# Averaging product of the two grouped RMSNorms: the two chunks' squares added on VectorE first, the later norm steps one unit later

## The chip, the cores and the metric

The kernel runs on one NeuronCore of a Trainium2 chip, in one launch. The metric is the device time of one execution in microseconds.

## The reference

One layer of a hybrid decoder for 256 tokens of width 1024, in float32: RMSNorm, one large input projection, three token mixers side by side (forgetting attention, Mamba-2 SSD, mLSTM), gated branch projections, an output projection, a residual, and then a mixture of 64 experts and a final RMSNorm. The change touches the group norm at the end of the SSD mixer and of the mLSTM mixer, each over 4 groups (heads here) of 256 channels:

```
def _group_rmsnorm(x, w, n_groups):
    shp = x.shape
    xg = x.reshape(shp[:-1] + (n_groups, shp[-1] // n_groups)).astype(jnp.float32)
    y = xg * lax.rsqrt(jnp.mean(xg * xg, axis=-1, keepdims=True) + RMS_EPS)
    return (y.reshape(shp) * w.astype(jnp.float32)).astype(x.dtype)
```

## The kernel before

Activations lie transposed: channels on the 128 partitions (8 chunks of 128), the 256 tokens along the row. The dense stage is a list `UNITS` of projection units, which `plan` writes out: each is a set of TensorE matmuls into a PSUM bank. Weights come in blocks of 1 MB into a ring of three slots. SyncE issues the load of a block when the units that read the slot's last block have finished (semaphore `proj`). Each weight is split into a high and a low part: ScalarE writes the high part (line 1172), VectorE the low one (line 1424, two instructions of half a block, called `block_low` here), and a product is then three matmuls (lines 794, 795 and 796). The block that the next pair of units needs is split at the first unit of the block before it.

Towards the end of the list come 24 gate units (numbered 0 to 23 here, 12 matmuls each, and one for the bias in every second pair), 24 branch units (0 to 23; they read the three mixers' outputs) and the output units. Two neighbouring units share a block. ScalarE takes tanh of a finished gate (line 1244). VectorE multiplies a finished branch product with its gate (line 1643) and so frees its bank.

The mixers' own steps ride along: `stages` writes a table `follow` that says behind which unit each step stands, and every engine walks the units in order and, at the end of each, the steps of its row. So the program order of all engines is written out by hand, and an engine that waits in one step holds up everything behind it. The first norm (k = 0, of SSD) stands from gate unit 0 on, the second (k = 1, of mLSTM) from gate unit 22 on, running into the branch units. A norm takes its four heads as two pairs, the second pair two units behind the first. Per head:

- `norm_sq`, ScalarE, line 1318: squares of the head's two chunks into two of the four `work` rows 6 to 9
- `norm_ms`, TensorE, line 960: two products with a constant matrix 1/256, summed in PSUM, so that every partition holds the mean square; it takes two matmul instructions per float32 product
- `norm_rt`, ScalarE, line 1326: the root. The function needs another table than tanh and exp (`ACT_TABLE_LOAD`)
- `norm_y`, VectorE, lines 1743 to 1754: a reciprocal of 128x256 and then the scaling of both chunks (two more instructions in the second norm)

The PSUM banks and the `work` rows alternate by head, so `norm_ms` of a pair waits for the roots of the pair before, and `norm_sq` of the second pair for the first pair's `norm_ms`. Between them stand the mLSTM's steps: `ml_a` (gate unit 1; scores on TensorE, line 972, masking on VectorE, exp on ScalarE), `ml_w` (gate unit 2, VectorE, lines 1774 to 1783), `ml_b` (gate unit 4, transposes, line 980) and `ml_c` (gate unit 5, line 992), which uses the norm's PSUM banks and so waits for all four roots. These repeat every 5 units for the 4 heads of the mLSTM. `y_split` of the second norm's result stands at branch unit 6. The lines of the table:

```
for pair in range(2):
    for lag, step in enumerate(("norm_sq", "norm_ms", "norm_rt")):
        follow[u0 + 2 * pair + lag] += [(step, 4 * k + 2 * pair + i) for i in range(2)]
    for i in range(2):
        follow[u0 + 3 * pair + 2 + i] += [("norm_y", 4 * k + 2 * pair + i)]
```

After the dense stage comes a short router stage and then the expert stage, in which 2 MB expert weights stream in until the end.

Of the kernel before, what the change touches and what calls it, by code (L numbers as in the profile page):

```python
# [9 lines left out]
ALU = mybir.AluOpType  # L10
# [57 lines left out]
def stages(units):  # L68

    first = {}  # L70
    for u, unit in enumerate(units):
        first.setdefault(unit[0], u)
    follow = [[] for _ in units]

    follow[1].append(("scales", 0))
    follow[4].append(("params", 0))
    for t in range(2):
        follow[3 + 2 * t].append(("scaled", t))
    follow[9].append(("small", 0))
    follow[12].append(("sums", 0))  # L80
    follow[16].append(("rows", 0))

    u0 = first["z"]
    for pair in range(8):
        for lag, k in enumerate(("fox_a", "fox_p", "fox_b", "fox_c")):
            follow[u0 + 2 * pair + lag].append((k, pair))

    u0 = first["mq"] + 3
    for s in range(20):
        if s < 4:  # L90
            follow[u0 + s] += [("ssd_x", 2 * s), ("ssd_x", 2 * s + 1), ("ssd_cb", s)]
        if 0 <= s - 1 < 16:
            follow[u0 + s] += [("ssd_a", s - 1)]
        if 0 <= s - 2 < 16:
            follow[u0 + s] += [("ssd_w", s - 2)]
        if 0 <= s - 4 < 16 and s % 2:
            follow[u0 + s] += [("ssd_c", s // 2 - 2)]

    def norm(k, u0):

        for pair in range(2):
            for lag, step in enumerate(("norm_sq", "norm_ms", "norm_rt")):
                follow[u0 + 2 * pair + lag] += [(step, 4 * k + 2 * pair + i) for i in range(2)]
            for i in range(2):
                follow[u0 + 3 * pair + 2 + i] += [("norm_y", 4 * k + 2 * pair + i)]

    norm(0, first["g"])
    for h in range(4):
        u = first["g"] + 1 + 5 * h
        for lag, step in ((0, "ml_a"), (1, "ml_w"), (3, "ml_b"), (4, "ml_c")):  # L110
            follow[u + lag] += [(step, h)]
    norm(1, first["g"] + 22)

    for b, s in enumerate((18, 20, 30)):
        follow[first["g"] + s] += [("y_split", b)]
    return follow, first


def build_trunk(nc, x, norm1_w, w_in, att_f_bias, ssd_conv_w, ssd_conv_b, ssd_dt_bias, ssd_a_log, ssd_d,
# [4 lines left out]
    T = x.shape[1]  # L124
# [23 lines left out]
    with ctx:  # L148
# [9 lines left out]
        def sem(name):  # L158
            return ctx.enter_context(nc.semaphore(name))
# [147 lines left out]
        OB = bank[6:8]  # L307
# [78 lines left out]
        ssd_out = sem("ssd_out")  # L386
        ssd_y = sem("ssd_y")
        nrm_sq = sem("nrm_sq")
        nrm_ms = sem("nrm_ms")
        nrm_rt = sem("nrm_rt")  # L390
        nrm_y = sem("nrm_y")
# [5 lines left out]
        ml_pt = sem("ml_pt")  # L397
        ml_out = sem("ml_out")
        ml_y = sem("ml_y")
        g_ready = sem("g_ready")  # L400
        u_ready = sem("u_ready")
        r_v = sem("r_v")
        wrt_ready = sem("wrt_ready")
# [325 lines left out]
        def _(pe):  # L729
# [68 lines left out]
            for u, (kind, n, part, chunk, half) in enumerate(UNITS):  # L798
# [46 lines left out]
                for stage, h in FOLLOW[u]:  # L845
# [105 lines left out]
                            pe.matmul(o[64 * i:64 * i + 64, P:T], xdt[:, 1, 128 * h + 64 * i:128 * h + 64 * i + 64],  # L951
                                      w2[i][:, T:384], start=False, stop=True).then_inc(ssd_out, 1)
                    elif stage == "norm_ms":
                        pe.wait_ge(nrm_sq, h + 1)
                        if h >= 2:
                            pe.wait_ge(nrm_rt, h - 1)
                        if h % 4 == 0:
                            pe.wait_ge(*((ssd_y, 16), (ml_y, 8))[h // 4])
                        for i in range(2):
                            mm = pe.matmul(OB[h % 2][:, 0:T], mean[:, :], work[:, 6 + 2 * (h % 2) + i, 0:T],  # L960
                                           start=(i == 0), stop=(i == 1))
                        mm.then_inc(nrm_ms, 1)
                    elif stage == "ml_a":
                        if h == 0:
                            pe.wait_ge(*FREED[max(u for u, unit in enumerate(UNITS) if unit[0] == "mv")])
# [438 lines left out]
        def _(dve):  # L1404
# [194 lines left out]
            for u, (kind, n, part, chunk, half) in enumerate(UNITS):  # L1599
# [60 lines left out]
                for stage, h in FOLLOW[u]:  # L1660
# [67 lines left out]
                    elif stage == "ssd_c":  # L1728
# [4 lines left out]
                        if h == 0:  # L1733
# [3 lines left out]
                        dve.wait_ge(ssd_y, 2 * c + 1)  # L1737
                        dve.scalar_tensor_tensor(yT[1][:, c, :], yT[1][:, c, :], 0.5, zu[:, c, :], ALU.mult, ALU.mult)\
                            .then_inc(ssd_y, 1)
                    elif stage == "norm_y":  # L1740
                        k, g = divmod(h, 4)
                        dve.wait_ge(nrm_rt, h + 1)
# [210 lines left out]
```

## Time and profile before

| what | value |
|---|---|
| median of 3 runs | 1389.51 us (1388.76 to 1390.32) |
| profiled execution, its own time | 1393.72 us |
| its span (first to last instruction) | 1392.0 us |
| TensorE matmuls busy | 1124.8 us, 81% of the span |
| VectorE busy | 541.5 us, 39% |
| ScalarE busy | 341.6 us, 25% |
| DMA | 471.85 MB, mean 339 GB/s |
| mean granted TensorE clock | 0.913 of full |

The shares are means over two very different parts. Up to about 475 us the dense stage runs, from then on the expert stage. How a timeline row is read: start, length, engine, line, operation, output and input tile with shapes, how many instructions are merged, and in brackets how long the engine had been idle before and what ended that. The start of a matmul is exact, its end is modelled, so ends of TensorE are taken from the starts of what follows.

### The profile page before, as it was taken

Reading aid. Unit: us, or ns where it says so; the run is one execution under the profiler, and the core shown is the slowest. Engines: PE = TensorE matmul, PEld = TensorE weight load, DVE = VectorE, ACT = ScalarE, POOL = GpSimd, SP = SyncE. Lnnn points to the kernel's source line nnn. Section 1 sums busy time; section 2 is a strip of 40 time slices with the busy share of each in tenths; the row PEclk is TensorE's granted clock in tenths of the full one; section 3 lists DMA queues with packets and bytes.
Section 4 is the critical chain, followed back from the end, with each engine's and each line's share of the span. In section 5 each row is a group of like instructions: output and inputs, shape, how many; then the busy total and the mean of one; then the engine's idle time right before and its main releaser. Section 6 shows DMA issues by size and latency. Waiting matters only on the chain.

```text
span 1392.0 us, 26560 instructions
## 1 busy us (share of the span) xinstructions
PE 1124.8 (81%) x11197; PEld 805.5 (58%) x11197; DVE 541.5 (39%) x1259; ACT 341.6 (25%) x655; POOL 21.3 (2%) x54
## 2 busy tenths in 40 slices
PE   8999999999999887877677776777766777766665
PEld 6999999888888764544344443344433444434342
DVE  6667768976696642212211112111122111221112
ACT  5555656764643310000000000000000000000001
POOL 6000000000000000000000000000000000000000
PEclk9999999999999999988888899888988898988997
DMA  7555334445588789999999999999999999999995
GB/s 221 162 182 182 122 122 152 152 134 198 170 297 296 310 351 424 428 428 428 429 428 429 429 429 427 428 429 429 428 429 429 429 428 428 428 429 428 427 425 238
DMA packets 89374, 471.85 MB, mean 339 GB/s; under 512 B 10409, under 2 KB 43317, under 8 KB 65761
## 3 DMA queue, kind: packets, MB, share of 16 engines
q1 hardware_dynamic: 83264, 470.30, 83.8%
q10 hardware_dynamic: 5504, 0.50, 0.3%
q8 instruction: 45, 0.74, 0.2%
q0 software_dynamic: 544, 0.17, 0.2%
q14 instruction: 17, 0.13, 0.0%
HBM read 469.91 MB, written 1.05 MB: 338 GB/s over the span
## 4 chain that ended last, share of the span: by engine, by line
PE 49%; DMA 44%; DVE 2%; ACT 2%; issue 1%; SPq 1%; DVEq 0%; ACTq 0%
DMA ybuf<-in_w_up 25%; DMA ring<-in_w_up 19%; PE bank L1043 10%; PE acc L794 9%; PE acc L795 9%; PE acc L796 9%; PE bank L1015 3%; PE bank L1067 2%; PE acc L1077 1%; DMA ring<-in_w_out 1%; PE bank L960 1%; SPq L628 0%; SPq L570 0%; PE acc L890 0%; DVE ring_parts L1424 0%
## 5 line engine op out<-in xcount | busy, mean ns | idle before, releaser
L1875 DVE SCALAR_TENSOR_TENSOR tmpu<-acc,bank 128x128 f32<-128x128 f32 x63 | 18.1, 288 | 642.0 <-ACT acc L1363 642.0
L1043 PE MATMUL bank<-ring,acc 128*32 128x256 f32 x1312 | 188.0, 452 | 44.7 <-DMA ybuf<-in_w_up 38.7
L1043 PE MATMUL bank<-ybuf,acc 128*32 128x256 f32 x1344 | 198.9, 456 | 1.6 <-issue 1.6
L1424 DVE TENSOR_TENSOR ring_parts<-ring,ring_parts 128x1024 fp32r<-128x1024 f32 x136 | 160.3, 1220 | 44.8 <-ACT ring_parts L1172 44.8
L794 PE MATMUL acc<-hbuf_parts,ring_parts 128*128 128x256 f32 x512 | 148.2, 289 | 0.0
L1172 ACT ACTIVATE ring_parts<-ring 128x1024 fp32r<-128x1024 f32 x136 | 135.9, 1050 | 45.3 <-DMA ring<-in_w_branch 30.2
L1361 ACT ACTIVATE zu<-bank 128x256 f32<-128x256 f32 x63 | 24.2, 384 | 500.6 <-PE bank L1043 500.6
L795 PE MATMUL acc<-hbuf_parts,ring_parts 128*128 128x256 f32 x512 | 145.4, 284 | 0.0
L796 PE MATMUL acc<-hbuf_parts,ring_parts 128*128 128x256 f32 x512 | 145.3, 284 | 0.0
L1043 PE MATMUL bank<-hbuf,acc 128*32 128x256 f32 x672 | 100.1, 459 | 45.7 <-DMA ybuf<-in_w_up 43.7
L1043 PEld LDWEIGHTS bank<-ring,acc 128*32 128x32 f32 x1312 | 81.8, 125 | 92.1 <-issue 70.1
L1043 PE MATMUL bank<-gbuf,acc 128*32 128x256 f32 x672 | 97.0, 448 | 40.3 <-DMA ring<-in_w_up 40.3
L1015 PEld LDWEIGHTS bank<-tmpu,work 128*128 128x128 f32 x992 | 113.2, 192 | 13.6 <-issue 13.6
L1015 PE MATMUL bank<-tmpu,work 128*128 128x64 f32 x992 | 117.2, 276 | 0.0
L794 PEld LDWEIGHTS acc<-hbuf_parts,ring_parts 128*128 128x128 f32 x512 | 98.6, 193 | 3.8 <-issue 2.7
L795 PEld LDWEIGHTS acc<-hbuf_parts,ring_parts 128*128 128x128 f32 x512 | 98.8, 193 | 0.0
L796 PEld LDWEIGHTS acc<-hbuf_parts,ring_parts 128*128 128x128 f32 x512 | 98.7, 193 | 0.0
L1043 PEld LDWEIGHTS bank<-hbuf,acc 128*32 128x32 f32 x672 | 44.1, 127 | 94.1 <-issue 73.0
L1077 PE MATMUL acc<-zu,work 32*128 32x256 f32 x1008 | 73.1, 404 | 31.2 <-ACT zu L1366 31.2
L1043 PEld LDWEIGHTS bank<-gbuf,acc 128*32 128x32 f32 x672 | 43.9, 124 | 86.7 <-issue 66.8
L1043 PEld LDWEIGHTS bank<-ybuf,acc 128*32 128x32 f32 x1344 | 85.5, 126 | 2.6 <-issue 2.1
L1077 PEld LDWEIGHTS acc<-zu,work 32*128 32x128 f32 x1008 | 46.0, 186 | 66.5 <-ACT zu L1366 65.0
(392 smaller groups left out, 1600.5 us busy)
## 6 DMA issues: line engine op xcount, KB each, us to landing
ybuf<-in_w_up SPq DMA_DIRECT2D x41, 2048.0 KB, 37.8
ring<-in_w_in SPq DMA_DIRECT2D x51, 1024.0 KB, 5.2
mbuf<-in_w_down SPq DMA_DIRECT2D x21, 2048.0 KB, 35.5
ring<-in_w_gate SPq DMA_DIRECT2D x20, 2048.0 KB, 33.4
ring<-in_w_up SPq DMA_DIRECT2D x20, 2048.0 KB, 37.8
ring<-in_w_down SPq DMA_DIRECT2D x20, 2048.0 KB, 36.0
hbuf<-in_w_gate SPq DMA_DIRECT2D x20, 2048.0 KB, 33.4
ybuf<-in_w_down SPq DMA_DIRECT2D x20, 2048.0 KB, 36.1
```

Source lines behind the costliest of these rows:

```text
L794: pe.matmul(to, ah, bh, start=start, stop=False)
L795: pe.matmul(to, ah, bl, start=False, stop=False)
L796: return pe.matmul(to, al, bh, start=False, stop=stop)
L960: mm = pe.matmul(OB[h % 2][:, 0:T], mean[:, :], work[:, 6 + 2 * (h % 2) + i, 0:T], start=(i == 0), stop=(i == 1))
L1015: mm = pe.matmul(GAB[:, 64 * c:64 * c + 64], h2p[:, t, c, :], pick[:, t, :], start=(t == 0), stop=(t == NT - 1))
L1043: mm = pe.matmul(GUB[32 * g:32 * g + 32, T * j:T * j + T], xg[:, c, 32 * j:32 * j + 32], w, start=(c == 0), stop=(c == KC - 1))
L1067: mm = pe.matmul(dn[32 * g:32 * g + 32, :], a, wd_s[b][:, c, T * g:T * g + T], start=(c == 0), stop=(c == HC - 1))
L1077: mm = pe.matmul(ACCB[g][:, T * t:T * t + T], comb[r, j, P * t:P * t + P], ysb[r, j, :], start=False, stop=True, skip_group_check=True)
L1172: act.activation(ring_parts[:, n % RING, 1, c, :], ring[:, n % RING, 0, c, :], ACT.Copy)\
L1361: act.activation(gus[:, j, :], GUB[:, T * j:T * j + T], ACT.Copy).then_inc(gu_copied, 1)
L1424: dve.tensor_tensor(ring_parts[:, n % RING, 0, c, :], ring[:, n % RING, 0, c, :], ring_parts[:, n % RING, 1, c, :].bitcast(F32), ALU.subtr ...
L1875: dve.scalar_tensor_tensor(gt1[:, j, :, :], tht[:, j, :, :], 1.0, tr[:, :, 0:64], ALU.add, ALU.mult)\
```

## The change

Between `norm_sq` and `norm_ms` comes a new step `norm_sum` on VectorE, which adds the second chunk's squares to the first's in place (128x256, float32, both in `work`). `norm_ms` then is one product in place of two and waits for the new semaphore `nrm_sum`. In the table the new step takes the place behind which `norm_ms` stood, and `norm_ms`, `norm_rt` and `norm_y` stand one unit later. A semaphore that nothing used is gone.

```diff
     def norm(k, u0):
         for pair in range(2):
-            for lag, step in enumerate(("norm_sq", "norm_ms", "norm_rt")):
+            for lag, step in enumerate(("norm_sq", "norm_sum", "norm_ms", "norm_rt")):
                 follow[u0 + 2 * pair + lag] += [(step, 4 * k + 2 * pair + i) for i in range(2)]
             for i in range(2):
-                follow[u0 + 3 * pair + 2 + i] += [("norm_y", 4 * k + 2 * pair + i)]
+                follow[u0 + 3 * pair + 3 + i] += [("norm_y", 4 * k + 2 * pair + i)]
...
                     elif stage == "norm_ms":
-                        pe.wait_ge(nrm_sq, h + 1)
+                        pe.wait_ge(nrm_sum, h + 1)
...
-                        for i in range(2):
-                            mm = pe.matmul(OB[h % 2][:, 0:T], mean[:, :], work[:, 6 + 2 * (h % 2) + i, 0:T],
-                                           start=(i == 0), stop=(i == 1))
-                        mm.then_inc(nrm_ms, 1)
+                        pe.matmul(OB[h % 2][:, 0:T], mean[:, :], work[:, 6 + 2 * (h % 2), 0:T], start=True, stop=True)\
+                            .then_inc(nrm_ms, 1)
...
+                    elif stage == "norm_sum":
+                        dve.wait_ge(nrm_sq, h + 1)
+                        sq = work[:, 6 + 2 * (h % 2):8 + 2 * (h % 2), 0:T]
+                        dve.tensor_tensor(sq[:, 0, :], sq[:, 0, :], sq[:, 1, :], ALU.add).then_inc(nrm_sum, 1)
```

The program order of VectorE at the first norm, before: from the `norm_y` of head 0 (reciprocal and two scalings) over `ml_w` (lines 1774 to 1783) to the reciprocal of head 1.

```order
L1743 RECIPROCAL acc<-acc 128x256
L1748 SCALAR_TENSOR_TENSOR ybuf<-ybuf,pc,acc 128x256 x2
L1774 ISA work,mls<-work,acc 128x256
L1774 ISA mls 128x1
L1776 ISA work,mls<-work,acc 128x128
L1776 ISA mls 128x1
L1779 SCALAR_TENSOR_TENSOR mls<-mls 128x2
L1780 TENSOR_TENSOR mls<-mls 128x2
L1781 RECIPROCAL mls<-mls 128x2
L1782 TENSOR_SCALAR work<-work,mls 128x256
L1783 TENSOR_SCALAR work<-work,mls 128x128
L1743 RECIPROCAL acc<-acc 128x256
```

And now, from inside `ml_w` to the reciprocal of head 1 (the line numbers have shifted: 1776 to 1785 are `ml_w`, 1745 is the reciprocal, 1741 the new add, 1422 is `block_low`):

```order
L1778 ISA work,mls<-work,acc 128x128
L1778 ISA mls 128x1
L1781 SCALAR_TENSOR_TENSOR mls<-mls 128x2
L1782 TENSOR_TENSOR mls<-mls 128x2
L1783 RECIPROCAL mls<-mls 128x2
L1784 TENSOR_SCALAR work<-work,mls 128x256
L1785 TENSOR_SCALAR work<-work,mls 128x128
L1745 RECIPROCAL acc<-acc 128x256
L1750 SCALAR_TENSOR_TENSOR ybuf<-ybuf,pc,acc 128x256 x2
L1741 TENSOR_TENSOR work<-work 128x256 x2
L1422 TENSOR_TENSOR ring_parts<-ring,ring_parts 128x1024 x2
L1745 RECIPROCAL acc<-acc 128x256
```

`ml_w` now stands ahead of the `norm_y` of head 0, and the adds of heads 2 and 3 stand right behind it, ahead of a `block_low`.

VectorE at the second norm, before: from the `block_low` of branch unit 4 (the block of branch units 6 and 7) over the `norm_y` of head 3 to the `block_low` of branch unit 6 (the block of branch units 8 and 9).

```order
L1424 TENSOR_TENSOR ring_parts<-ring,ring_parts 128x1024 x2
L1743 RECIPROCAL thb<-thb 128x256
L1751 SCALAR_TENSOR_TENSOR ybuf<-ybuf,pc,thb 128x256
L1753 SCALAR_TENSOR_TENSOR ybuf<-mbuf,ybuf 128x256
L1751 SCALAR_TENSOR_TENSOR ybuf<-ybuf,pc,thb 128x256
L1753 SCALAR_TENSOR_TENSOR ybuf<-mbuf,ybuf 128x256
L1424 TENSOR_TENSOR ring_parts<-ring,ring_parts 128x1024 x2
L1643 SCALAR_TENSOR_TENSOR zu<-gbuf,acc 128x512
```

And now, between the same two `block_low` (1755 is the second scaling of a chunk, 1753 the first):

```order
L1422 TENSOR_TENSOR ring_parts<-ring,ring_parts 128x1024 x2
L1745 RECIPROCAL acc<-acc 128x256
L1753 SCALAR_TENSOR_TENSOR ybuf<-ybuf,pc,acc 128x256
L1755 SCALAR_TENSOR_TENSOR ybuf<-mbuf,ybuf 128x256
L1753 SCALAR_TENSOR_TENSOR ybuf<-ybuf,pc,acc 128x256
L1755 SCALAR_TENSOR_TENSOR ybuf<-mbuf,ybuf 128x256
L1745 RECIPROCAL thb<-thb 128x256
L1753 SCALAR_TENSOR_TENSOR ybuf<-ybuf,pc,thb 128x256
L1755 SCALAR_TENSOR_TENSOR ybuf<-mbuf,ybuf 128x256
L1753 SCALAR_TENSOR_TENSOR ybuf<-ybuf,pc,thb 128x256
L1755 SCALAR_TENSOR_TENSOR ybuf<-mbuf,ybuf 128x256
L1422 TENSOR_TENSOR ring_parts<-ring,ring_parts 128x1024 x2
```

The `norm_y` of head 2 has moved behind the first `block_low`, so that two of them, heads 2 and 3, stand between it and the next.

ScalarE at the first norm, before: from the tanh of the first finished gate (line 1244) to the high part of a block (line 1172) and the roots of the second pair.

```order
L1244 ACTIVATE gbuf<-acc 128x512
L1326 ACT_TABLE_LOAD
L1326 ACTIVATE acc<-bank,eps 128x256 x2
L1318 ACTIVATE work<-ybuf 128x2x256 x2
L1244 ACT_TABLE_LOAD
L1244 ACTIVATE gbuf<-acc 128x512
L1172 ACTIVATE ring_parts<-ring 128x1024 x2
L1326 ACT_TABLE_LOAD
L1326 ACTIVATE acc<-bank,eps 128x256
L1326 ACTIVATE thb<-bank,eps 128x256
```

And now (1242 is the tanh, 1316 the squares, 1324 the root, 1170 the high part, 1336 the copy of `ml_b`):

```order
L1242 ACTIVATE gbuf<-acc 128x512
L1316 ACTIVATE work<-ybuf 128x2x256 x2
L1242 ACTIVATE gbuf<-acc 128x512
L1324 ACT_TABLE_LOAD
L1324 ACTIVATE acc<-bank,eps 128x256 x2
L1170 ACTIVATE ring_parts<-ring 128x1024 x2
L1336 ACTIVATE work<-bank 128x384
L1324 ACTIVATE acc<-bank,eps 128x256
L1324 ACTIVATE thb<-bank,eps 128x256
L1170 ACTIVATE ring_parts<-ring 128x1024 x2
```

The squares of the second pair moved ahead of the second tanh, the first pair's roots behind it, and between the two pairs of roots no other function stands any more.

## Rows read from the trace of the kernel before

**Rows 1.** The page, part 2 (granted clock, DMA share) and part 4 (chain that ended last).
```profile
PEclk9999999999999999988888899888988898988997
DMA  7555334445588789999999999999999999999995
...
PE 49%; DMA 44%; DVE 2%; ACT 2%; issue 1%; SPq 1%; DVEq 0%; ACTq 0%
```

**Rows 2.** The chain from 270 to 460 us in order of time: start us, us, what.
```profile
291.79 1.73 PE bank L960 x8
...
397.80 0.47 PE acc L794
...
442.84 7.61 DMA ring<-in_w_out
```

**Rows 3.** TensorE at the first norm and (379.19) the second: start us, us, engine, line, operation.
```profile
302.06 1.99 PE L960 MATMUL bank<-work,mean 128*128 128x256 f32 x8 [1.65 <-ACT work L1318]
...
307.10 0.48 PE L820 MATMUL acc<-bias_rows,bias_of 128*128 128x512 f32 x1
...
310.16 0.59 PE L992 MATMUL bank<-work,ybuf 128*128 128x256 f32 x2
...
379.19 1.89 PE L960 MATMUL bank<-work,mean 128*128 128x256 f32 x8
```

**Rows 4.** ScalarE's timeline at the first norm, and (from 372.20) at the second.
```profile
298.76 0.58 ACT L1244 ACTIVATE gbuf<-acc 128x512 f32<-128x512 f32 x1
299.36 1.28 ACT L1326 ACT_TABLE_LOAD   x1
300.65 0.84 ACT L1326 ACTIVATE acc<-bank,eps 128x256 f32<-128x256 f32 x2
301.38 1.15 ACT L1318 ACTIVATE work<-ybuf 128x512 f32<-128x512 f32 x2
...
372.20 0.60 ACT L1244 ACTIVATE mbuf<-acc 128x512 f32<-128x512 f32 x1 [1.08 <-PE acc L796]
372.70 2.00 ACT L1172 ACTIVATE ring_parts<-ring 128x1024 fp32r<-128x1024 f32 x2
```

**Rows 5.** VectorE's timeline at the first norm.
```profile
301.16 1.75 DVE L1743 RECIPROCAL acc<-acc 128x256 f32<-128x256 f32 x1 [0.86 <-ACT acc L1326]
...
303.74 0.42 DVE L1774 CUSTOM_DVE_ANT_0 work<-work,acc 128x256 f32<-128x256 f32 x1
```

**Rows 6.** VectorE's timeline at the second norm.
```profile
376.52 1.75 DVE L1743 RECIPROCAL acc<-acc 128x256 f32<-128x256 f32 x1 [0.38 <-ACT acc L1326]
...
379.68 0.42 DVE L1753 SCALAR_TENSOR_TENSOR ybuf<-mbuf,ybuf 128x256 f32<-128x256 f32 x1
...
383.52 2.35 DVE L1424 TENSOR_TENSOR ring_parts<-ring,ring_parts 128x1024 fp32r<-128x1024 f32 x2
385.79 1.46 DVE L1643 SCALAR_TENSOR_TENSOR zu<-gbuf,acc 128x512 f32<-128x512 f32 x2
...
396.44 2.35 DVE L1424 TENSOR_TENSOR ring_parts<-ring,ring_parts 128x1024 fp32r<-128x1024 f32 x2
```

**Rows 7.** Stretches: busy us of each engine, granted clock (PEclk), DMA share.
```profile
300.20:302.00 1.80, 0.21 (x1) 0.00 (x0) 0.94 (x2) 1.79 (x5) 0.00 (x0) 1.00 0.30 30
587.00:590.40 3.40, 2.31 (x26) 2.04 (x29) 0.57 (x2) 0.28 (x1) 0.00 (x0) 1.00 1.03 439
590.60:593.80 3.20, 2.83 (x28) 1.06 (x20) 0.00 (x0) 0.32 (x1) 0.00 (x0) 0.50 1.01 430
604.30:607.50 3.20, 0.13 (x4) 0.00 (x0) 2.35 (x4) 0.00 (x0) 0.00 (x0) 1.00 1.02 435
607.70:614.30 6.60, 5.87 (x56) 2.78 (x60) 0.00 (x0) 0.00 (x0) 0.00 (x0) 0.50 1.02 434
460.00:470.00 10.00, 10.00 (x59) 8.45 (x58) 3.92 (x13) 3.27 (x4) 0.00 (x0) 1.00 0.43 183
381.00:391.00 10.00, 10.00 (x46) 8.27 (x45) 9.70 (x15) 2.49 (x3) 0.00 (x0) 1.00 0.91 314
```

More of the change, by code:

```diff
@@ L388, in build_trunk @@
         nrm_sq = sem("nrm_sq")
+        nrm_sum = sem("nrm_sum")
         nrm_ms = sem("nrm_ms")
@@ L399, in build_trunk @@
         ml_y = sem("ml_y")
-        g_ready = sem("g_ready")
         u_ready = sem("u_ready")
```

## The prediction

> **What bounds the kernel now.** Two regimes have to be told apart, and the shares of the whole span do not do it, so I read the page's slices and chain first [rows 1]. The granted clock is full in every slice of the dense stage, up to about 475 us, and the DMA share is low there; from about 500 us on the DMA share is 9 to the end. So the end is set by a stream of expert weights that no edit here touches, but which begins only when the dense stage lets it: at 460 to 470 us TensorE is busy for 10.00 of 10.00 us, and the DMA engines for 0.43 [rows 7]. A shift of TensorE in the dense stage therefore passes to the end one for one. Read second was the chain from 270 to 460 us [rows 2]. It stays on TensorE over both norms, goes through the averaging products of line 960, and also shows the one DMA, of 7.61 us at 442.84 us, whose start TensorE's progress sets. What TensorE gains or waits near 300 and 380 us is the change's price.
>
> Read third were the timelines at the norms. TensorE waits once, 1.65 us ahead of the second pair's products at 302.06 us, for ScalarE's squares [rows 3]. ScalarE is late there because it takes the first pair's roots, with their table load, ahead of those squares [rows 4]. At the second norm VectorE goes through long pieces of work without a break [rows 6].
>
> **The products removed.** The 32 instructions of line 960 become 16. A group of 8 takes 1.73 us (at 291.79 us), so each pair of heads saves half of that, 0.87 us, and four pairs save 3.46 us [rows 2]. All of it is on the path.
>
> **The adds.** Eight instructions of 128x256 on VectorE. The trace has none of them; the nearest row is a scaling of the same size, 0.42 us [rows 6]. Bounds: 0.2 us, half of that, should it be an easier form, and 0.84 us, twice that, should its two large operands be read one after the other. I take 0.42 us, as a scaling by `mbuf` also reads two large operands. Two in a row cost some 0.8 us of VectorE; at the bounds 0.4 us more or less for each pair. What counts is not this price but where they stand, since TensorE now waits for VectorE.
>
> **Table loads.** Two rows fewer on ScalarE, 1.28 us each [rows 4]. The first norm's roots are no longer parted by a tanh. I cost this at nothing by itself: ScalarE's earlier or later finish is counted where someone waits for it.
>
> **The first norm, worked out.** The first pair's products cost 0.87 us less, so gate unit 3, which ended at 302.06 - 1.65 = 300.4 us by the modelled end (its last matmul's pace gives about 300.25 us), now gives way at 299.4 us. The squares of heads 2 and 3 stand ahead of the second tanh and are there early: the old wait goes. Late next is VectorE. ScalarE takes the tanh of unit 3 at 299.5 us (0.58 us), the table load (1.28 us), and has the first root at 301.85 us (0.84 us for two); VectorE begins `norm_y` of head 0 at about 302.0 us [rows 4, 5]. That takes 303.74 - 301.16 = 2.58 us, and only behind it stand the adds of heads 2 and 3: the first is done at 302.0 + 2.58 + 0.42 = 305.0 us. TensorE has finished gate unit 4 (a bias and 12 matmuls, 3.06 us, as from 307.10 to 310.16 us [rows 3]) at 302.45 us and idles for 2.55 us. Before, from the end of the wait to gate unit 5 it was 307.10 - 302.06 = 5.04 us, for the products, unit 4 and the transposes; without the unit and half the products that is 5.04 - 3.06 - 0.87 = 1.1 us, so gate unit 5 starts at 306.15 us. Sum so far: -0.95 us, in place of -0.87 - 0.87 - 1.65 = -3.4 us, had nothing come up in place of the old wait. `ml_c`, one unit on, needs the last root; by the same chain ScalarE has it at about 307.7 us, and TensorE comes there at 309.2 us: no wait.
>
> **The second norm, worked out.** TensorE comes 0.95 us earlier. ScalarE's tanh of 372.20 us moves to 371.3 us, the high part (2.00 us) ends at 373.8 us, and the second pair's squares, now ahead of the roots, wait for the first pair's products (one branch unit of 12 matmuls later, 2.72 us, as 46 matmuls, those cut at its edges among them, fill 10.00 us [rows 7], done for head 0 at about 374.3 us). Squares 1.15 us, table load 1.28 us, first root 0.45 us and the hand-overs: VectorE's `norm_y` of head 0 starts at 377.4 us, 0.9 us later than the 376.52 us of before [rows 4, 6]. In this norm it takes (383.52 - 376.52) / 2 = 3.5 us, so it ends at 380.9 us and the first add behind it is there at 381.3 us. TensorE, which began these products at 379.19 us [rows 3], now comes there at 379.19 - 0.95 - 0.87 + 2.72 = 380.1 us and waits 1.2 us. Behind them it is 381.3 - 379.19 - 2.72 - 0.87 = -1.5 us against before, -1.4 us with the restart.
>
> Then comes the place that decides. On VectorE follow from 381.6 us, with nothing to wait for: a `block_low` 2.3 us, a gate product 0.65, `norm_y` of head 1 3.5, a gate product 0.65, a `block_low` 2.3, and then, as the order shows, `norm_y` of heads 2 and 3 with 3.5 us each, 16.4 us in all, to 398.0 us; less 0.1 us where neighbours overlap it is 397.9 us [rows 6]. The next `block_low` is the low part of the block that branch unit 8 reads. Before it began at 396.44 us, and half its 2.35 us, 1.2 us, are what TensorE needs; it started at 397.80 us, its own end of branch unit 7 [rows 2, 6]. Now `block_low` begins at 397.9 us and branch unit 8 starts at 399.1 us. TensorE, ready at 397.7 - 1.4 = 396.3 us, waits 2.8 us. Sum: 399.1 - 397.80 = **+1.3 us**, whatever was saved ahead of it: the 3.46 us and the old wait are all spent, since VectorE is the engine that this end hangs on. No later wait gives it back: TensorE is without a gap from there.
>
> **The clock.** After the old idle of 1.8 us the granted clock stayed full (1.00 in that stretch, and 9 in the slices that follow) [rows 1, 7]. After a stretch of 3.2 us in which TensorE was busy for 0.13 us, the next 6.6 us ran at 0.50, and after 3.4 us with 2.31 us of small products, 3.2 us ran at 0.50 [rows 7]. Level 0.50 is 1.2 GHz in place of 2.4 GHz and, where TensorE is the bound, costs half its stretch: 1.6 us for the shorter, 3.3 us for the longer. The two long new waits of 2.55 and 2.8 us lie between an idle that did not lower the clock and one that did. Bounds for each: 0 and 3.3 us; I take one of the two to cost 1.6 us, the price of the nearest stretch, since each is nearer to the upper row than to the lower but a fall of the clock depends on how the wait lies to the engine's other work.
>
> The Trainium skill (TensorE: Matmul & The Clock Gate, section What's actually happening) says that throttled is the default state and that activity releases it, in two levels only, which speaks against a change that trades work for idle time; the trace agrees on the two levels (0.50 and 1.00 [rows 7]). By the row of 1.8 us alone the change would be +1.3 us, by the rule, taken to throttle at both waits, +4.5 us.
>
> **Sum.** -0.95 us up to gate unit 5, -1.4 us up to branch unit 8, +1.3 us from there (the one that passes on), +1.6 us for the clock: together +2.9 us. On the profiled execution, 1393.72 us, that is 1396.6 us; its own time lies 4.2 us above the median of the runs, so on the median, 1389.51 us, it is **1392.4 us**. What a measurement of this kernel can tell from no change is about 0.2%, 2.8 us.
>
> **Rivals.**
> 1. *The waits come, the clock holds.* For it: 1.8 us did nothing. 1389.5 + 1.3 = 1390.8 us. Chance 0.20.
> 2. *The clock falls at both waits.* For it: both are of a length. 1389.5 + 1.3 + 3.2 = 1394.0 us. Chance 0.23.
> 3. *Only the second norm's queue is shorter than worked out*, so that the `block_low` for branch unit 8 is there by 396.4 us (any saving of over 2.7 us in VectorE's 20 us from 377.4 us, as with shorter reciprocals, or a root that comes much earlier). Then -1.4 us stays: 1388.1 us. Against it: the pieces are measured ones of 1.75 and 2.35 us. Chance 0.10.
> 4. *Faster: VectorE is early in both norms.* If the first adds too are there when TensorE comes (by 302.45 us, which needs the first root 2.55 us sooner), the gain is the whole 3.46 us and the old wait of 1.65 to 1.8 us: 1389.5 - 3.46 - 1.7 = 1384.3 us. It decides from the point where `norm_y` of head 0 begins ahead of 299.5 us; ScalarE's table load is in the way. Chance 0.07.
>
> That the change doesn't do what it says is shut out by the order: half of line 960's rows are gone, and the adds stand there.
>
> **How the numbers follow.** The forecast, one fall of the clock, has 0.40. The range takes in rivals 1 and 2 with the unknown of 0.4 us each way on VectorE's pieces, and reaches down to rival 3, up by another 1 us for a longer stretch at the half level: 1388.4 to 1395.0 us. Slower by over 0.2% means over 1392.3 us: all of rival 2 and over half of the forecast, 0.47. Faster by over 0.2% is rival 4 and a little of rival 3, 0.08. The rest, 0.45, is the same.
>
> **What would show it.** Right: 16 records of line 960; a wait of about 2.5 us ahead of those at 305.0 us, ended by VectorE (`work`); branch unit 8 at about 399 us behind a VectorE wait of about 2.8 us; a stretch at 0.50 behind one of them; and the expert stage the same, only shifted. Wrong: no wait at 396 to 399 us; the adds at much over 0.6 us; or a DMA named as what ends these waits.

## The result and the profile after

The changed kernel is slower: 1395.88 us median of 5 runs (1392.52 to 1399.49) against 1389.73 us (1388.76 to 1390.32), a ratio of 1.0038 with a 95% interval of 1.0024 to 1.0052. Timed once more on another occasion (e1 below) it stood at 1.0028, 1.0013 to 1.0042. Both are slower beyond their intervals, and 3.3 to 5.8 us is what the two have in common. The time itself lies 0.9 us above the range that was forecast.

The execution profiled after took 1394.3 us, the second shortest of the five, with a span of 1392.5 us. TensorE's timeline, the three places at which it waits (start us, us, engine, line, operation, and in brackets the idle time and what ended it), and behind the third the fourth and fifth matmul of branch unit 8:

```profile
305.40 1.33 PE L959 MATMUL bank<-work,mean 128*128 128x256 f32 x4 [2.53 <-DVE work L1741]
...
383.52 1.13 PE L959 MATMUL bank<-work,mean 128*128 128x256 f32 x4 [1.13 <-DVE work L1741]
...
401.32 0.47 PE L794 MATMUL acc<-ring_parts,ybuf_parts 128*128 128x512 f32 x1 [3.02 <-DVE ring_parts L1422]
...
402.34 0.63 PE L794 MATMUL acc<-ring_parts,ybuf_parts 128*128 128x512 f32 x1
402.77 0.63 PE L795 MATMUL acc<-ring_parts,ybuf_parts 128*128 128x512 f32 x1
```

The old wait for ScalarE [rows 3] is gone, and three for VectorE have come: 2.53 us ahead of gate unit 5, 1.13 us ahead of branch unit 3 and 3.02 us ahead of branch unit 8. The first two are ended by the add of line 1741, the third by `block_low`. The last two rows show something else: the matmuls start 0.43 us apart, where they had 0.23 us by the 46 in 10 us of [rows 7], those cut at both edges left out of the count.

VectorE's timeline, first at the first norm and then in the stretch up to branch unit 8:

```profile
302.35 1.75 DVE L1745 RECIPROCAL acc<-acc 128x256 f32<-128x256 f32 x1 [1.76 <-ACT acc L1324]
304.13 0.88 DVE L1750 SCALAR_TENSOR_TENSOR ybuf<-ybuf,pc,acc 128x256 f32<-128x256 f32 x2
304.93 0.75 DVE L1741 TENSOR_TENSOR work<-work 128x256 f32<-128x256 f32 x2
...
379.54 1.75 DVE L1745 RECIPROCAL acc<-acc 128x256 f32<-128x256 f32 x1 [2.25 <-ACT acc L1324]
...
383.05 0.75 DVE L1741 TENSOR_TENSOR work<-work 128x256 f32<-128x256 f32 x2
...
392.96 1.75 DVE L1745 RECIPROCAL acc<-acc 128x256 f32<-128x256 f32 x1
...
396.46 1.74 DVE L1745 RECIPROCAL thb<-thb 128x256 f32<-128x256 f32 x1
...
399.95 2.35 DVE L1422 TENSOR_TENSOR ring_parts<-ring,ring_parts 128x1024 fp32r<-128x1024 f32 x2
```

The two adds together take 0.75 us; they are late only because they stand behind `norm_y` of head 0, which starts at 302.35 and 379.54 us. The reciprocals at 392.96 and 396.46 us are `norm_y` of heads 2 and 3, and the `block_low` that branch unit 8 needs follows at 399.95 us, where it began at 396.44 us [rows 6].

The stretches of the three waits and of what follows (busy us of PE, PEld, DVE, ACT, POOL; granted clock; DMA share; GB/s), and after them the stretch in which the output units begin:

```profile
302.50:305.40 2.90, 0.38 (x2) 0.00 (x0) 2.86 (x5) 2.07 (x3) 0.00 (x0) 1.00 0.64 250
306.30:309.50 3.20, 3.20 (x11) 2.52 (x10) 3.20 (x3) 2.09 (x5) 0.00 (x0) 0.50 0.00 0
...
398.30:401.30 3.00, 0.00 (x1) 0.01 (x1) 2.93 (x6) 1.17 (x1) 0.00 (x0) 1.00 0.56 170
402.00:405.00 3.00, 3.00 (x9) 2.35 (x8) 3.00 (x3) 3.00 (x5) 0.00 (x0) 0.50 1.02 382
440.00:460.00 20.00, 19.96 (x94) 16.21 (x93) 12.97 (x16) 7.68 (x10) 0.00 (x0) 1.00 0.88 312
```

Behind the first and the third wait the clock is granted at 0.50 for the next stretch, as behind the idle stretches of [rows 7]. Of 440 to 460 us TensorE is busy for 19.96 us. In the kernel before the same stretch held idle time:

```profile
440.00:460.00 20.00, 18.89 (x91) 15.15 (x90) 14.29 (x17) 8.76 (x13) 0.00 (x0) 1.00 0.88 321
```

Its 1.1 us of idle time are two waits for VectorE:

```profile
443.24 0.66 PE L783 MATMUL bank<-ident,zu 128*128 128x128 f32 x4 [0.44 <-DVE zu L1648]
454.58 0.66 PE L748 MATMUL acc<-ident,xs 128*128 128x128 f32 x4 [0.67 <-DVE xs L1652]
```

The chain leads to the second from the load of an output block that took 7.61 us [rows 2]. Neither wait is in the trace after, so 1.1 us of the delay does not show at the end. That a later TensorE does away with them is likely but not shown: in e2 below, which is late too, the second is there again with 0.67 us.

How much of the delay the dense stage had at its end can be read from two rows of ScalarE that stand in both traces: a high part shortly ahead of the first norm, and the third of the four squares of the residual, shortly ahead of the router stage. Before, then after:

```profile
279.88 1.99 ACT L1172 ACTIVATE ring_parts<-ring 128x1024 fp32r<-128x1024 f32 x2
...
465.14 0.64 ACT L1345 ACTIVATE thb<-xs 128x512 f32<-128x512 f32 x1 [6.60 <-DVE xs L1652]
```
```profile
280.17 1.99 ACT L1170 ACTIVATE ring_parts<-ring 128x1024 fp32r<-128x1024 f32 x2
...
468.78 0.63 ACT L1343 ACTIVATE thb<-xs 128x512 f32<-128x512 f32 x1 [5.78 <-DVE xs L1650]
```

From one to the other it is 185.26 us before and 188.61 us after: **+3.35 us** within the stretch that the change touches. The same difference is given for each experiment below as its dense shift. It is free of what varies from run to run ahead of 280 us and in the expert stage, but it is one execution, while the medians are of many. Counted from the same high part, branch unit 8 starts at 397.80 - 279.88 = 117.9 us before [rows 2] and at 401.32 - 280.17 = 121.15 us after, 3.2 us later. Nearly the whole delay is thus there already, and what the second fall of the clock adds behind it is about what the missing idle time takes off.

### The profile page after: what moved, and what is told of

Same layout as the page of the kernel before. It is cut to its first block, busy times and chain, and to the rows that moved or that the text cites. A ratio compares the mean times of both kernels' runs of the same rounds, so it can differ in the third digit from the quotient of the medians.

```text
span 1392.5 us, 26534 instructions
## 1 busy us (share of the span) xinstructions
PE 1119.9 (80%) x11181; PEld 802.2 (58%) x11181; DVE 544.2 (39%) x1267; ACT 338.4 (24%) x653; POOL 21.0 (2%) x54
## 4 chain that ended last, share of the span: by engine, by line
PE 47%; DMA 44%; DVE 4%; SPq 2%; ACT 2%; issue 1%; ACTq 0%; DVEq 0%
DMA ybuf<-in_w_up 24%; DMA ring<-in_w_up 17%; PE bank L1041 10%; PE acc L794 9%; PE acc L796 8%; PE acc L795 8%; PE bank L1013 3%; PE bank L1065 2%; DMA ring<-in_w_down 2%; PE acc L1075 1%; SPq L628 1%; DVE ring_parts L1422 1%; DVE acc L1745 0%; DMA ring<-in_w_in 0%; SPq L570 0%
```

## The experiments

Theory Q, formed from these rows: VectorE's order makes the three waits, the adds' own time is of no account, and the clock falls behind the longer waits. All runs are timed against the kernel before on the same chip.

| run | median us | ratio to before, 95% interval | dense shift us |
|---|---|---|---|
| e1 changed kernel again | 1393.53 | 1.0028 (1.0013 to 1.0042) | +3.5 |
| e2 move only | 1392.15 | 1.0018 (1.0006 to 1.0029) | +1.9 |
| e3 adds first | 1390.52 | 1.0006 (0.9995 to 1.0017) | +0.4 |
| e4 waits filled | 1391.63 | 1.0014 (1.0004 to 1.0023) | +0.7 |
| e5 adds first, late `norm_y` | 1384.73 | 0.9965 (0.9951 to 0.9979) | -5.8 |
| e6 the same with two products | 1388.48 | 0.9986 (0.9976 to 0.9996) | -2.5 |
| e7 one product, no adds | 1405.77 | 1.0111 (1.0095 to 1.0126) | +1.0 |
| e8 adds at the old places | 1404.58 | 1.0109 (1.0092 to 1.0126) | +12.0 |
| e9 late `norm_y` alone | 1388.75 | 0.9994 (0.9985 to 1.0004) | -2.1 |
| e10 adds first, wait filled by 16 | 1395.04 | 1.0031 (1.0018 to 1.0044) | -1.3 |
| e11 adds first, wait filled by 12 | 1388.11 | 0.9986 (0.9976 to 0.9997) | -2.1 |

The kernel before stood at 1389.46 us beside e1 to e4, 1389.77 beside e5 to e8, 1390.65 beside e9 and e10 and 1390.32 beside e11; its single runs lay between 1386.7 and 1394.9 us.

**e1: the changed kernel again.**

> The changed kernel once more, to see its spread. In its trace the dense stage ended 3.4 us later than before, while the median lay 6.1 us higher with a spread of 7 us. Theory Q (VectorE's queue makes TensorE wait at gate unit 5, at branch unit 3 and at branch unit 8, and the clock falls behind the first and the last): median 1393.0 to 1396.5 us, the dense stage 3 to 4 us later in this trace too. Rival E (something in the expert stage is slower as well): median at or over 1396 us, and a shift there that grows past the dense stage's.

1393.53 us, and a dense shift of +3.5 us. The waits are of the same lengths to 0.01 us (2.53, 1.13 and 3.03 us), and the clock falls behind the first and the third again (0.56 on average from 308 to 311 us and 0.50 from 404 to 407 us). Rival E has no support: the median is 4.1 us over before, and the dense stage accounts for 3.5 us of it.

**e2: the move without the adds.** Against the changed kernel:

```
-                        pe.wait_ge(nrm_sum, h + 1)
+                        pe.wait_ge(nrm_sq, h + 1)
...
+                        for i in range(2):
+                            mm = pe.matmul(OB[h % 2][:, 0:T], mean[:, :], work[:, 6 + 2 * (h % 2) + i, 0:T],
+                                           start=(i == 0), stop=(i == 1))
+                        mm.then_inc(nrm_ms, 1)
...
-                    elif stage == "norm_sum":
```

> The order of the changed kernel without its adds, with two products per head: the norm steps one unit later and nothing else. Theory Q: no wait for VectorE at either pair of products, since nothing of VectorE stands ahead of them; what is left is the wait of branch unit 8 behind norm_y of heads 2 and 3, about 2 us, and at most one fall of the clock. 1390.3 to 1392.5 us. Rival M (the move alone is the loss): 1395 us or more. Rival S (the adds are the loss, the move costs nothing): 1389 us or less, with no wait at branch unit 8.

1392.15 us, as theory Q had it. TensorE's timeline and two stretches:

```profile
397.10 0.47 PE L793 MATMUL acc<-ring_parts,ybuf_parts 128*128 128x512 f32 x1 [2.87 <-DVE ring_parts L1423]
```
```profile
393.90:397.10 3.20, 0.34 (x2) 0.03 (x1) 3.10 (x7) 1.18 (x1) 0.00 (x0) 1.00 0.60 154
398.00:401.00 3.00, 3.00 (x9) 2.33 (x8) 3.00 (x4) 3.00 (x4) 0.00 (x0) 0.50 1.03 378
```

The one wait left is that of branch unit 8. It is 2.87 us, not 2, and the clock falls behind it. The move alone thus costs 2.7 us of the median and 1.9 us of the dense stage, though it also takes away the old wait of 1.65 us, more than half of e1's 4.1 us.

**e3: the adds ahead of `norm_y`.**

```
     def norm(k, u0):
         for pair in range(2):
...
-            for i in range(2):
-                follow[u0 + 3 * pair + 3 + i] += [("norm_y", 4 * k + 2 * pair + i)]
...
     norm(0, first["g"])
+    for h in range(4):
+        follow[first["g"] + (3, 4, 6, 7)[h]] += [("norm_y", h)]
```

and the same behind the second norm, so that the steps keep their units and only change places within one.

> The changed kernel with the adds of heads 2 and 3 placed ahead of norm_y of head 0 in both norms. Theory Q: the waits ahead of gate unit 5 and branch unit 3 go, and with the first the first fall of the clock; the wait ahead of branch unit 8 stays, at 3 us or more since TensorE is there earlier; the dense stage ends 1.4 us earlier than before the change, less one fall of 1.6 us: 1388.3 to 1390.5 us. Rival S (the adds themselves cost, wherever they stand): 1393 us or more.

1390.52 us, at the upper end of what was expected and 3.0 us under e1. The first two waits are gone. That of branch unit 8 is longer, since TensorE comes earlier, and so is the stretch at the half level:

```profile
396.24 0.76 PE L796 MATMUL acc<-ring_parts,ybuf_parts 128*128 128x512 f32 x1 [3.62 <-DVE ring_parts L1424]
```
```profile
395.60:402.20 6.60, 5.96 (x14) 4.74 (x15) 6.60 (x7) 5.15 (x5) 0.00 (x0) 0.50 0.68 249
402.40:406.00 3.60, 3.60 (x18) 2.95 (x16) 2.77 (x3) 0.00 (x0) 0.00 (x0) 1.00 0.01 4
```

Branch unit 8 does start 1.4 us sooner than in the kernel before, counted from the same high part (at 279.70 us here: 116.5 us against 117.9 us). That the dense stage still ends 0.4 us later is the work of this one longer fall, which e11 prices below.

**e4: the waits filled.** Idle products ahead of each wait, on constants and into a bank that nothing needs then:

```
                     elif stage == "norm_ms":
+                        if h in (2, 6):
+                            pe.wait_ge(nrm_rt, h - 1)
+                            for _ in range({2: 12, 6: 5}[h]):
+                                pe.matmul(OB[0][:, 0:P], mean[:, :], ident[:, :], start=True, stop=True)
                         pe.wait_ge(nrm_sum, h + 1)
```

and 13 more, behind a wait for the last root, ahead of branch unit 8.

> The changed kernel with 30 idle products of 128x128 on TensorE, results never used, in the three waits (12 ahead of gate unit 5, 5 ahead of branch unit 3, 13 ahead of branch unit 8), sized to end before what is waited for. Theory C (each fall of the clock costs 1.6 us): the units start at the same times behind the waits, the clock stays full, and the time is 3.2 us under that of the changed kernel, about 1392 us. Rival W (the waits alone cost, the half level is hidden): the same as the changed kernel, within 1 us.

1391.63 us, and the dense shift falls from +3.35 and +3.5 to +0.7 us:

```profile
304.50:307.00 2.50, 2.50 (x25) 2.50 (x23) 2.46 (x5) 1.77 (x2) 0.00 (x0) 1.00 0.54 210
307.00:315.00 8.00, 8.00 (x41) 6.73 (x40) 7.74 (x11) 4.39 (x6) 0.00 (x0) 1.00 0.30 97
398.30:401.30 3.00, 2.96 (x27) 2.77 (x25) 2.93 (x6) 1.10 (x1) 0.00 (x0) 1.00 0.60 147
401.40:409.00 7.60, 7.60 (x33) 6.04 (x34) 7.60 (x7) 4.50 (x5) 0.00 (x0) 1.00 0.65 224
```

```profile
307.11 1.13 PE L967 MATMUL bank<-work,mean 128*128 128x256 f32 x4
...
401.38 0.47 PE L794 MATMUL acc<-ring_parts,ybuf_parts 128*128 128x512 f32 x1
```

TensorE now works through both stretches, and the clock is 1.00 behind them. Counted from the same high part, at 281.87 us here, the products ahead of gate unit 5 start where they did (25.2 us behind it in all three traces). Branch unit 8 starts at 119.5 us, 1.6 us sooner than in the changed kernel: the first fall had made VectorE late too, and that delay reached branch unit 8. In all, the two falls are worth 2.7 us of the dense stage, against 3.2 us expected: 1.6 us for the first and 1.1 us behind branch unit 8. Beside e1 the median fell by 1.9 us only; the run-to-run spread is larger than what is missing.

**e5: adds first, and `norm_y` of heads 2 and 3 late.** In the second norm they stand at branch units 6 and 9, `y_split` at 10:

```
+    for h in range(4):
+        follow[first["g"] + 22 + (3, 4, 8, 11)[h]] += [("norm_y", 4 + h)]
...
-    for b, s in enumerate((18, 20, 30)):
+    for b, s in enumerate((18, 20, 34)):
```

> The changed kernel with the adds ahead of norm_y of head 0 and, in the second norm, norm_y of heads 2 and 3 at branch units 6 and 9 in place of 4 and 5, y_split behind them at branch unit 10. Theory Q: all three waits and both falls go, so the 3.46 us of products and the old wait of 1.65 us come out at last: 4.5 to 5 us under the kernel before, about 1385 us. Rival E (a shift of the dense stage is eaten by the expert stage or its loads): within 2 us of the kernel before, with the dense stage 4.5 us earlier in the trace.

1384.73 us, 0.9965 of the kernel before: 5.0 us faster and the best of all versions run. The row of 180 us over both norms shows TensorE without a wait of note; the same row of the kernel before has it busy for 177.13 us:

```profile
280.00:460.00 180.00, 179.29 (x852) 148.41 (x851) 137.76 (x221) 89.41 (x122) 0.00 (x0) 1.00 0.68 239
```

So 2.2 us of idle time are gone, not only the old wait of 1.65 us, and with the 3.46 us of products that is close to the dense shift of -5.8 us.

**e6: this order, without the adds and with two products.** The edits of e5 and e2 together.

> The same order as e5_late with the two products per head of before and no adds: what of that gain is the order alone. Theory Q: no waits, the old wait of 1.65 us gone, no products saved: 1387.5 to 1388.5 us, and so 3 to 3.5 us over e5_late. Rival O (the halved products are worth nothing, the order is all): the same as e5_late within 1 us.

1388.48 us. The order alone brings 1.3 us against the kernel before, and halving the products, once nothing waits for the adds, 1388.48 - 1384.73 = 3.75 us, against 3.46 us worked out from the row of 1.73 us (the dense shifts differ by 3.3 us).

**e7: one product and no adds**, the changed kernel without its `norm_sum` step. It leaves the second chunk's squares out of the mean.

> The changed kernel's order with one product per head and no adds: it leaves the second chunk's squares out of the mean. Against the changed kernel it takes away the 8 adds alone. Theory Q: as e3_adds_first, since only what stands ahead of the adds made them late: no wait at gate unit 5 and branch unit 3, a wait of 3 us or more at branch unit 8 with the clock falling behind it, 1389 to 1391 us. Rival S (the adds' own 0.4 us each matter): over 1.5 us less than e3_adds_first.

Neither expectation can be read from its time, which was badly chosen as a measure: another mean gives other values to the router, and the expert stage took up one expert more. Two rows of the costliest groups, of before and of this run, with the number of instructions behind the x:

```profile
L1875 DVE SCALAR_TENSOR_TENSOR tmpu<-acc,bank 128x128 f32<-128x128 f32 x63 | 18.1, 288 | 642.0 <-ACT acc L1363 642.0
```
```profile
L1872 DVE SCALAR_TENSOR_TENSOR tmpu<-acc,bank 128x128 f32<-128x128 f32 x64 | 18.4, 288 | 655.4 <-ACT acc L1360 655.4
```

Its dense stage can be read: no wait at gate unit 5 or branch unit 3, a gap of 4 us at branch unit 8 with the half level behind it, and a shift of +1.0 us where e3 had +0.4 us. Taking the adds away gives nothing that e3 had not: their own time costs nothing that is seen.

**e8: the adds without the move.**

```
-            for lag, step in enumerate(("norm_sq", "norm_sum", "norm_ms", "norm_rt")):
+            for lag, step in ((0, "norm_sq"), (1, "norm_sum"), (1, "norm_ms"), (2, "norm_rt")):
...
-                follow[u0 + 3 * pair + 3 + i] += [("norm_y", 4 * k + 2 * pair + i)]
+                follow[u0 + 3 * pair + 2 + i] += [("norm_y", 4 * k + 2 * pair + i)]
```

> The adds without the move: the kernel before with one product per head, each pair's adds in the row of its products, norm_y and roots where they stood. Theory Q: the adds of heads 2 and 3 now stand behind norm_y of heads 0 and 1 and a block_low, so TensorE waits some 6 to 8 us ahead of gate unit 4 and 4 to 6 us in the second norm, with the clock falling behind each: 1398 to 1403 us, worse than the changed kernel. Rival M (the move is what costs): at or under the kernel before.

1404.58 us, a little worse still than expected. TensorE's timeline at the two waits:

```profile
307.70 2.08 PE L959 MATMUL bank<-work,mean 128*128 128x256 f32 x4 [8.08 <-DVE work L1741]
...
391.55 2.07 PE L959 MATMUL bank<-work,mean 128*128 128x256 f32 x4 [5.47 <-DVE work L1741]
```

With the adds, the move was needed: without it the loss is 14.8 us, against 4.1 us in e1. The loss is not the adds' own time, but what stands on VectorE ahead of something that TensorE needs: `norm_y` ahead of an add here and in e1, two of them ahead of a `block_low` in e2.

**e9: the late `norm_y` alone**, with the adds still behind `norm_y` of head 0.

```
-                follow[u0 + 3 * pair + 3 + i] += [("norm_y", 4 * k + 2 * pair + i)]
+                at = 3 * pair + 3 + i if (k, pair) != (1, 1) else (8, 11)[i]
+                follow[u0 + at] += [("norm_y", 4 * k + 2 * pair + i)]
```

> The changed kernel with one edit of e5_late alone: in the second norm norm_y of heads 2 and 3 at branch units 6 and 9 and y_split at branch unit 10; the adds stay behind norm_y of head 0. Theory Q: the wait of branch unit 8 and the fall of the clock behind it go, the wait ahead of gate unit 5 with its fall and the 1.1 us ahead of branch unit 3 stay: -1.4 us carried, +1.6 us for one fall: 1389.5 to 1391 us, and in the trace no wait near 400 us. Rival V (VectorE is the bound in the second norm as a whole, so that a later norm_y only moves the wait): a wait of 2 us or more further on, between 400 and 425 us, and 1392 us or more.

1388.75 us, 0.75 us under the lower end, beside a kernel before that stood about 1 us higher than in the first measurements. The wait of branch unit 8 is gone and none of 2 us has come further on, which is against rival V. What came out other than expected is the clock:

```profile
303.89 1.13 PE L960 MATMUL bank<-work,mean 128*128 128x256 f32 x4 [2.53 <-DVE work L1742]
```
```profile
303.90:309.00 5.10, 5.10 (x25) 4.36 (x26) 5.07 (x7) 3.60 (x6) 0.00 (x0) 1.00 0.01 3
395.00:405.00 10.00, 10.00 (x46) 8.28 (x45) 9.49 (x14) 5.39 (x5) 0.00 (x0) 1.00 0.90 308
```

This is the wait of 2.53 us again, to 0.01 us that of the changed kernel, and here the clock stays at 1.00 behind it. So a wait of that length lowers the clock in some executions and in others not (two of the three traces that hold it show the fall).

**e10: e3 with its wait filled** by 16 idle products, as in e4.

> e3_adds_first with 16 idle products of 128x128 on TensorE, results never used, in the wait of 3.8 us ahead of branch unit 8, about 3.6 us. In e3_adds_first the clock stood at 0.50 for 6.8 us behind that wait. Theory C: branch unit 8 starts at the same time, the clock stays at 1.00 and the dense stage ends 3 us earlier than in e3_adds_first, by about 1387.5 us. Rival W (the half level is hidden or the stretch comes whatever TensorE does): within 1 us of e3_adds_first.

1395.04 us: slower than e3, though the clock did what theory C says (1.00 behind the wait) and the dense stage ended 1.7 us earlier than in e3, not 3 us. The loss is behind it. The page's row on the loads of program code, of e3 and of this run (packets, MB, share), and the waits of TensorE from 500 us on for nothing that the profile shows (us in total, times, longest):

```profile
q8 instruction: 45, 0.74, 0.2%
```
```profile
PE bank L1043 <- issue: 7.6, 3, 5.7
```
```profile
q8 instruction: 81, 1.33, 0.4%
```
```profile
PE bank L1047 <- issue: 47.4, 12, 7.2
```

**e11: the same with 12 idle products in place of 16.**

> e10_first_filled with 12 idle products in place of 16, some 2.7 us of the 3.8 us. In e10_first_filled the dense stage ended earlier, as theory C had it, but the expert stage lost more than that, with 81 packets of program code loaded in place of 45 and TensorE standing up to 7.0 us for nothing that the profile shows. Theory P (where the longer program puts the expert loop costs the loads): with fewer instructions the packets fall back to 45 or so and the time to about 1388 us, with the clock at 1.00 behind the wait. Rival X (idle products at this place disturb the expert stage in another way): 45 packets and still 1394 us or more. Rival N (the number of instructions isn't what decides): 81 packets again, 1394 us or more.

1388.11 us, as theory P had it, 6.9 us under e10 for four products fewer:

```profile
q8 instruction: 45, 0.74, 0.2%
```
```profile
PE bank L1047 <- issue: 15.3, 5, 6.2
```
```profile
392.00:395.70 3.70, 2.76 (x23) 2.54 (x22) 3.60 (x7) 1.70 (x1) 0.00 (x0) 1.00 0.79 246
395.80:403.00 7.20, 7.20 (x33) 5.69 (x32) 7.20 (x8) 3.91 (x5) 0.00 (x0) 1.00 0.55 174
```

The clock stays at 1.00, and the dense shift is -2.1 us against e3's +0.4 us: a stretch of 6.8 us at the half level had cost 2.5 us there. The four products more bring the loads of code from 45 packets to 81, and the waits for nothing that the profile shows from 15.3 to 47.4 us. But it is not a length of the program beyond which this comes, since e4, with 30 idle products ahead of the expert stage, has

```profile
q8 instruction: 46, 0.75, 0.2%
```

and 17.1 us of such waits. Where the added instructions make the later code lie would fit all of these; it was not tried, nor which engine's code the loads bring. That the loads cause the waits is likely, as they come and go together, but not shown.

## Why the prediction was wrong

- **The mechanism of the order: right.** Forecast waits of 2.55, 1.2 and 2.8 us, measured 2.53, 1.13 and 3.02 us, each ended by VectorE's instruction that was named. The adds took 0.75 us for two, against 0.8 us. That VectorE's order makes the loss, and not the adds' own time, e2, e3, e8 and e9 showed.
- **The step that failed: "I take one of the two to cost 1.6 us".** In both traces of the changed kernel the clock fell behind both waits, and e4 measured what the two falls cost in the dense stage: 2.7 us, not 1.6. The rows between which I had bounded it (1.8 us without a fall, 3.2 us with one) could not decide it for 2.55 and 2.8 us, and e9 shows why: 2.53 us does both. The sum also let the end hang on VectorE "whatever was saved ahead of it", as if a fall at the first wait would not reach branch unit 8. It did: 1.6 of the 2.7 us arrive there, since VectorE's `norm_y` of head 0 itself came late. Branch unit 8 started 3.2 us later than before; without falls, in e4, it was 1.6 us, near the +1.3 us that the sum had for it.
- **"No later wait gives it back" was wrong by 1.1 us.** The row of the 7.61 us load [rows 2] was read as something that TensorE sets; there was also idle time behind it, which the changed kernel's trace has no longer. This pulled the other way, so that the dense stage ended 3.35 us later against the +2.9 us of the sum. That these two lie so close is in part luck: two errors nearly cancel.
- **"Passes to the end one for one", and a range without the runs' spread.** The first median is 6.15 us over the kernel before, and the dense stage accounts for 3.35 us of it (1389.7 + 3.4 = 1393.1 us). The missing 2.8 us are what puts it above the range, and the second fall of the clock does not explain them. The second median, 1393.53 us, agrees with the dense stage, and so does the median of all 13 runs of the changed kernel, 1393.6 us. The range took in VectorE's pieces and the clock but nothing for the runs' spread, 7 us in the first five (1392.5 to 1399.5). What made those longer is open. The traces show only that parts which the change does not touch vary by microseconds: the high part ahead of the first norm starts at 280.17 us in the one and at 281.71 us in the other trace of the changed kernel, and from the square of the residual to the end it is 923.7 and 924.3 us, against 926.9 us in the kernel before, so there the changed kernel's are the shorter ones.
- The chance of slower, 0.47, was the largest of the three, but close to that of no change, where it should have been well above it with both falls in the sum. Rival 2, both falls, had 0.23 and 1394.0 us. Its condition came true; its time is near e1's 1393.53 us partly because the 1.1 us are not in it.

## What to carry to other kernels

A short instruction put between two engines' work costs what stands ahead of it on its engine, not what it takes: 0.4 us of add made waits of 2.5 us behind a `norm_y`, and cost nothing that is seen once it stood first. When steps are moved later as a group, look for where two long ones now stand together ahead of something that the bounding engine needs, and move the long ones that have slack instead (here `norm_y`, wanted only at branch unit 16). A new wait of a length between one that left the clock alone and one that was followed by a fall should be priced as able to do both, and a fall also delays the engines that feed the bounding one. A forecast against a median of few runs needs their spread in its range.

## What was unexpected of the hardware

- The same wait of 2.53 us was followed by some 3.2 us at a granted clock of about 0.50 in two executions (after, e1) and by 1.00 in a third (e9). The Trainium skill (TensorE: Matmul & The Clock Gate, section What's actually happening) has activity as what releases the throttle; e4 and e11 agree, since idle products of no use kept the clock at 1.00.
- Sixteen idle products in place of twelve raised the code loads from 45 to 81 packets and the median by 6.9 us (by 6.6 us when each is taken against the kernel before beside it), while thirty in e4 left the loads at 46. The Trainium skill (Runtime: NRT & Kernel Launch, section Instruction fetch mechanics) says that a taken branch to code outside the loaded window stalls until that code is fetched; the waits of up to 7.2 us for nothing that the profile shows would fit, but no run here shows where the branches lie. So added instructions can cost more, far behind their own place, than a change brings, and an experiment that adds instructions should have this row read beside it.
